# Splitting the first slab, running slabs one unit ahead of a scan, and reordering cached values in a one-core decoder step

## What was changed

The token input loses its zero padding (640 to 544 columns). The first slab is loaded, rounded and subtracted in two halves, between the parts of the tokens. The loads of decays for the first two scan steps no longer wait for the store of the new convolution state, which comes after them. One slab unit is done ahead of the scan, so that every step does the units that came half a step later, and the last step has none behind it. The convolution's first three taps wait for the padding alone; the last one waits for GpSimd's copies of the new state too. The cached values are summed in the order 0, 1, 3, 4, 5, 6, 2, 7, and a wait for al_done is added in the scan's evacuation.

```diff
 LN_EPS, RMS_EPS = 1e-5, 1e-6
 
 SLAB = 1024
+HALF = SLAB // 2
 RING = 4
 TMP = 576
 UP3, UP4 = SEQ + 2 + NSEQ * (LS + 2), SEQ + 3 + NSEQ * (LS + 3)
...
 NBLK = NB0 + NOV
 W1S, W2S = KT * D, FF // P * D
 SKIP = 2048
+V_ORDER = (0, 1, 3, 4, 5, 6, 2, 7)
 
 
 C_ID, C_TRI, C_STRI, C_SUF, C_ONE = 0, 128, 256, 384, 512
...
         cvprev = place("cvprev", [P, CT, NSEQ, 3], F32, t0)
         cvnew = place("cvnew", [P, CT, NSEQ + 1, 3], F32, t0 + 2304)
 
-        xraw = place("xraw", [P, KT, TPAD], F32, r_m)
+        xraw = place("xraw", [P, KT, T], F32, r_m)
         wdt = place("wdt", [P, KT + 1, HEADS], F32, t0 + 15392)
         dtb = place("dtb", [P, 2, HEADS], F32, t0 + 5920)
         sp = place("sp", [P, 6, TT * HEADS], F32, t0 + 6176)
...
                 sp_.dma_start(xraw[:, 2 * c:2 * c + 2], A["xT"][:, 2 * c:2 * c + 2]).then_inc(x_in[c], 16)
 
             load_x(0)
-            load(0)
+            sp_.dma_start(raw[:, 0, 0:HALF], A["slabs"][0][:, 0:HALF]).then_inc(raw_half, 16)
             load_x(1)
+            sp_.dma_start(raw[:, 0, HALF:SLAB], A["slabs"][0][:, HALF:SLAB]).then_inc(raw_in[0], 16)
             load_x(2)
             load_x(3)
             load(1)
...
                     load(RING + m, i, 4)
 
 
-            sp_.wait_ge(pads, 2 * N_X)
-            sp_.dma_start(A["cvnew"], cvnew[:]).then_inc(stored, 16)
-
             sp_.wait_ge(dt_v, 3)
             sp_.dma_start(A["acs"], acsT[:]).then_inc(acs_st, 16)
             sp_.wait_ge(acs_st, 16)
-            sp_.wait_ge(stored, 16)
-            sp_.wait_ge(x_lo, 4)
+            sp_.wait_ge(x_lo, 5)
+            sp_.wait_ge(dt_mm, 1)
 
             def load_bc(it):
                 g, c = divmod(it, CHUNKS)
...
 
             load_bc(0)
             load_bc(1)
+            sp_.wait_ge(pads, 2 * N_X)
+            sp_.dma_start(A["cvnew"], cvnew[:]).then_inc(stored, 16)
+            sp_.wait_ge(stored, 16)
             load_ef(1)
             for it in range(STEPS):
                 b = S0["S"] + 2 * it
...
 
             def first_unit():
 
-                pe.wait_ge(w_lo, RING + 1)
                 for kk in range(KT):
+                    if kk == KT // 2:
+                        pe.wait_ge(w_lo, RING + 1)
                     if kk % 2 == 0:
-                        pe.wait_ge(x_lo, kk // 2 + 1)
+                        pe.wait_ge(x_lo, kk // 2 + 2)
                     for m, (w, x) in enumerate(((wh, xh), (wh, xl), (wl, xh))):
                         for half in range(2):
                             r = nc.tensor.matmul(ps[:, half, 0:HT], w[:, 0, kk * P:kk * P + P], x[:, kk, half * HT:half * HT + HT],
...
 
             pe.wait_ge(dt_v, 3)
             pe.wait_ge(dt_a, 4)
+            slab_unit(S0["S"], U0["S"], xh, xl)
             for it in range(STEPS):
                 g, c = divmod(it, CHUNKS)
                 b, u, at_ = S0["S"] + 2 * it, U0["S"] + 2 * it, slice(c * P, c * P + P)
...
                         r = nc.tensor.matmul(ps[:, 7, j * P:j * P + P], hT[:, g % 2, j * P:j * P + P], cT,
                                              start=True, stop=True)
                 r.then_inc(pe_a, 1)
-                slab_unit(b, u, xh, xl)
+                slab_unit(b + 1, u + 1, xh, xl)
                 pe.wait_ge(mready, it + 1)
                 pe.wait_ge(btok_ready, it + 1)
                 for h in range(HG):
...
                                      xdt[:, h * HD:h * HD + HD], Mt[:, it % 2, h], start=True, stop=True)
                 pe.wait_ge(xdtd_ready, it + 1)
                 nc.tensor.matmul(ps[:, 4, :], btok[:], xdtd[:], start=True, stop=True).then_inc(pe_b, 1)
-                slab_unit(b + 1, u + 1, xh, xl)
+                if it + 1 < STEPS:
+                    slab_unit(b + 2, u + 2, xh, xl)
 
 
             def sample_in(g):
...
                     slot = {0: 2, 1: 0, 2: 1, 7: 2}[b]
                     pe.wait_ge(Z[f"kvb_in{slot}"], 16 * ({0: 1, 7: 2}.get(b, NSEQ // 2 + 1)))
                     values = kv[slot][:]
-                pe.wait_ge(Z["s_own"], 2 * NSEQ + b + 1)
+                pe.wait_ge(Z["s_own"], 2 * NSEQ + n_ + 1)
                 vb = values.rearrange("p (m n) -> p m n", m=2)
                 for h in range(MH):
                     for m in range(2):
-                        r = nc.tensor.matmul(ps[SAMP * h:SAMP * h + SAMP, 4, 0:MHD], Pm[:, b % 2, m, h],
-                                             vb[:, m, h * MHD:(h + 1) * MHD], start=b == 0 and m == 0, stop=b == NSEQ - 1 and m == 1)
+                        r = nc.tensor.matmul(ps[SAMP * h:SAMP * h + SAMP, 4, 0:MHD], Pm[:, n_ % 2, m, h],
+                                             vb[:, m, h * MHD:(h + 1) * MHD], start=n_ == 0 and m == 0, stop=n_ == NSEQ - 1 and m == 1)
                 r.then_inc(Z["kvb_used"], 1)
 
             for k in range(KT):
...
 
             def high_x(c):
                 act.wait_ge(x_in[c], 16)
-                nc.scalar.activation(xh[:, 2 * c:2 * c + 2], xraw[:, 2 * c:2 * c + 2, 0:T], ACT.Copy).then_inc(x_hi, 1)
+                nc.scalar.activation(xh[:, 2 * c:2 * c + 2], xraw[:, 2 * c:2 * c + 2], ACT.Copy).then_inc(x_hi, 1)
 
             high_x(0)
-            split(0)
-            for c in range(1, 4):
+            act.wait_ge(raw_half, 16)
+            nc.scalar.activation(wh[:, 0, 0:HALF], raw[:, 0, 0:HALF], ACT.Copy).then_inc(x_hi, 1)
+            high_x(1)
+            act.wait_ge(raw_in[0], 16)
+            nc.scalar.activation(wh[:, 0, HALF:SLAB], raw[:, 0, HALF:SLAB], ACT.Copy).then_inc(w_hi, 1)
+            for c in range(2, 4):
                 high_x(c)
             split(1)
 
...
                 if r < 6:
                     if r == 5:
                         act.wait_ge(Z["spill"], 32 * (2 * k + 1))
+                    if r == 1 and k:
+                        act.wait_ge(Z["al_done"], 2 * k)
                     if r == 2 and k:
                         act.wait_ge(Z["spill"], 32 * 2 * k)
                     evacuate(b, u, ACT.Copy)
...
             W = TT * HEADS
 
             def low_x(c):
-                dve.wait_ge(x_hi, c + 1)
-                v.tensor_tensor(xl[:, 2 * c:2 * c + 2], xraw[:, 2 * c:2 * c + 2, 0:T], xh[:, 2 * c:2 * c + 2].bitcast(F32),
+                dve.wait_ge(x_hi, c + 2 if c else 1)
+                v.tensor_tensor(xl[:, 2 * c:2 * c + 2], xraw[:, 2 * c:2 * c + 2], xh[:, 2 * c:2 * c + 2].bitcast(F32),
                                 ALU.subtract).then_inc(x_lo, 1)
 
             low_x(0)
-            low(0)
-            for c in range(1, 4):
+            dve.wait_ge(x_hi, 2)
+            v.tensor_tensor(wl[:, 0, 0:HALF], raw[:, 0, 0:HALF], wh[:, 0, 0:HALF].bitcast(F32), ALU.subtract).then_inc(x_lo, 1)
+            low_x(1)
+            dve.wait_ge(w_hi, 1)
+            v.tensor_tensor(wl[:, 0, HALF:SLAB], raw[:, 0, HALF:SLAB], wh[:, 0, HALF:SLAB].bitcast(F32), ALU.subtract).then_inc(w_lo, 1)
+            for c in range(2, 4):
                 low_x(c)
             low(1)
 
...
                 slot, out, n_ = tmp[:, m % RING], cv[:, m % 2, 0:UP4 - 3], UP4 - 3
                 w = lambda k: wcv[:, m, k:k + 1] if i is None else wcv[:, ds(ix(m, i, 4), 1), k]
                 dve.wait_ge(evac, ix(m + 3, i, 4))
-                dve.wait_ge(pads, 2 * m + 2 if i is None else i * 8 + 2 * m + 2)
+                dve.wait_ge(pads, 2 * m + 1 if i is None else i * 8 + 2 * m + 1)
                 dve.wait_ge(silu_done, ix(m + 1, i, 4))
                 c_.done(v.tensor_scalar(out, slot[:, 3:3 + n_], w(3), w(4), ALU.mult, ALU.add))
                 for k in (2, 1):
                     c_.sync()
                     c_.done(v.scalar_tensor_tensor(out, slot[:, k:k + n_], w(k), out, ALU.mult, ALU.add))
                 c_.sync()
+                dve.wait_ge(pads, 2 * m + 2 if i is None else i * 8 + 2 * m + 2)
                 v.scalar_tensor_tensor(out, slot[:, 0:n_], w(0), out, ALU.mult, ALU.add).then_inc(tmp_free, 1)
                 low(m + 2, i, 4)
 
...
             def own_q(b):
                 own(Qm[:, b % 2], q[:, :, SEQ:T], b, b - 1)
 
-            def own_p(b):
-                own(Pm[:, b % 2].rearrange("p m h t -> p (m h) t"), PTs[:].rearrange("p m h t -> p (m h) t"), b, NSEQ + b - 1)
+            def own_p(n_):
+                buf, src = (ap.rearrange("p m h t -> p (m h) t") for ap in (Pm[:, n_ % 2], PTs[:]))
+                if n_ >= 2:
+                    old = LS * V_ORDER[n_ - 2]
+                    dve.wait_ge(Z["kvb_used"], NSEQ + n_ - 1)
+                    c_.done(v.memset(buf[:, :, old:old + LS], 0.0))
+                at_ = slice(LS * V_ORDER[n_], LS * V_ORDER[n_] + LS)
+                v.tensor_copy(buf[:, :, at_], src[:, :, at_]).then_inc(Z["s_own"], 1)
 
             dve.wait_ge(tmp_free, RING + U0["M"])
             c_.done(v.memset(Qm[:], 0.0))
```

More of the change, by code:

```diff
@@ L299, in build @@
         raw_in = [sem(f"raw_in{i}") for i in range(RING)]
+        raw_half = sem("raw_half")
         w_hi = sem("w_hi")
@@ L916, in sample_scores, with sample_values @@
```

(5 more changed lines are left out.)

## What the kernel has to compute

```python
def decoder_layer(l, x, mem_k, mem_v, sc_prev, cv_prev, h_prev):
    mix, ... = token_mixers(x, mem_k, mem_v, sc_prev, cv_prev, h_prev, ...)
    x = layer_norm(ALPHA * x + mix, ln1_g[l], ln1_b[l])
    ffn = hier_moe(x.reshape(b * L, D_MODEL), ...)
    x = layer_norm(ALPHA * x + ffn, ln2_g[l], ln2_b[l])

def token_mixers(x, mem_k, mem_v, sc_prev, cv_prev, h_prev, ...):
    proj = x @ w_in                     # then split into sc_b, sc_c, sc_x, z, xbc, dt_raw, q, gate_logits
    u = sc_c * sc_x
    v, sc_new = causal_depthwise_conv(u, sc_prev, w_sconv)
    y_a = (sc_b * v) @ w_sconv_out
    xbc_c, cv_new = causal_depthwise_conv(xbc, cv_prev, w_ssd_conv)   # 4 taps
    xbc_c = jax.nn.silu(xbc_c + b_ssd_conv)                           # xs, B and C
    y_s, h_new = ssd_chunked_scan(xs, dt, a, bm, cm, h_prev)          # 4 chunks x 4 groups for the prompt
    y_b = gated_rmsnorm(y_s + d_skip * xs, z, norm_w) @ w_ssd_out
    probs = softmax(q . mem_k / sqrt(256))                            # 4 heads, 256 memory tokens
    y_m = (probs . mem_v) @ w_mem_out
    return (g0 * y_a + g1 * y_b + g2 * y_m) @ w_o, sc_new, cv_new, h_new
```

## The kernel as it stood

| | us |
|---|---|
| median of 3 runs (1619.64 to 1622.9) | 1622.62 |
| the profiled execution's own time | 1620.36 |
| its span in the trace | 1618.5 |
| PE busy (share of the span) | 1485.6 (92%) |
| DVE busy | 692.0 (43%) |
| ACT busy | 454.4 (28%) |
| ScalarE copy wh<-raw of a slab (L1159), mean, x152 | 1.055 |
| VectorE subtraction wl<-raw,wh of a slab (L1590), mean, x152 | 1.221 |
| idle time of TensorE before expert matmuls (L1082), ended by weight loads | 63.4 |

### Profiler output for the unedited kernel

How to read it: one execution, slowest core, us unless ns; L and a number is a source line. 1 busy time by engine, 2 the same in 40 slices (tenths; PEclk the granted TensorE clock), 3 DMA queues, 4 the chain that set the end, 5 groups by cost and what they waited for, 6 DMA issues and landing times.

```text
span 1618.5 us, 34670 instructions
## 1 busy us (share of the span) xinstructions
PE 1485.6 (92%) x14388; PEld 1190.9 (74%) x14388; DVE 692.0 (43%) x1226; ACT 454.4 (28%) x873; POOL 170.7 (11%) x356
## 2 busy tenths in 40 slices
PE   7999899999999999999999979958978787897897
PEld 7999799999988999999988769744534343443442
DVE  4766576675789572233444325562111011111115
ACT  4533545445222451123343333111100000010000
POOL 0000000000000000000000000003423232333320
PEclk9999999999999999999999999978989899999998
DMA  5222435434548322262355443775999999999994
GB/s 210 66 91 78 128 115 165 141 101 143 182 154 298 116 80 102 82 216 89 126 194 186 184 195 102 283 326 224 419 423 422 422 419 422 391 407 421 419 398 171
DMA packets 86705, 368.64 MB, mean 228 GB/s; under 512 B 14280, under 2 KB 37520, under 8 KB 71568
## 3 DMA queue, kind: packets, MB, share of 16 engines
q1 hardware_dynamic: 80432, 357.76, 58.2%
q0 software_dynamic: 6144, 8.95, 1.5%
HBM read 345.20 MB, written 29.31 MB: 231 GB/s over the span
## 4 chain that ended last, share of the span: by engine, by line
PE 71%; DMA 18%; DVE 6%; ACT 2%; issue 2%; SPq 1%; POOL 0%; DVEq 0%; POOLq 0%; ACTq 0%
PE ps L624 34%; DMA arena<-in_w 16%; PE ps L1082 8%; PE ps L765 5%; PE ps L1101 4%; PE ps L978 3%; PE ps L870 3%; PE ps L852 3%; PE ps L717 1%; PE ps L714 1%; DVE cv L1651 1%; DMA kv<-in_vc 1%; PE ps L881 1%; PE ps L1066 1%; DVE wl L1590 1%
## 5 line engine op out<-in xcount | busy, mean ns | idle before, releaser
L1082 PE MATMUL ps<-arena,xT 128*32 128x256 f32 x4096 | 256.8, 403 | 64.0 <-DMA arena<-in_w 63.4
L1590 DVE TENSOR_TENSOR wl<-raw,wh 128x1024 fp32r<-128x1024 f32 x152 | 184.6, 1221 | 166.6 <-ACT wh L1159 166.3
L1082 PEld LDWEIGHTS ps<-arena,xT 128*32 128x32 f32 x4096 | 132.2, 115 | 164.2 <-issue 48.4
L624 PE MATMUL ps<-xh,wh 128*128 128x272 f32 x1136 | 244.8, 297 | 6.0 <-DVE wl L1590 6.0
L624 PE MATMUL ps<-xh,wl 128*128 128x272 f32 x1136 | 235.0, 288 | 0.0
L624 PE MATMUL ps<-xl,wh 128*128 128x272 f32 x1136 | 234.2, 288 | 0.0
L624 PEld LDWEIGHTS ps<-xh,wh 128*128 128x128 f32 x1136 | 179.3, 188 | 17.7 <-issue 13.2
L624 PEld LDWEIGHTS ps<-xl,wh 128*128 128x128 f32 x1136 | 178.4, 188 | 0.0
L624 PEld LDWEIGHTS ps<-xh,wl 128*128 128x128 f32 x1136 | 177.4, 189 | 0.0
L1159 ACT ACTIVATE wh<-raw 128x1024 fp32r<-128x1024 f32 x152 | 159.1, 1055 | 38.9 <-PE ps L978 20.8
L2233 DVE TENSOR_TENSOR hbuf<-sg,ps 128x128 f32<-128x128 f32 x64 | 18.4, 288 | 310.2 <-ACT sg L1459 310.2
(11 more groups left out here) (404 smaller groups left out, 2338.0 us busy)
## 6 DMA issues: line engine op xcount, KB each, us to landing
arena<-in_w SPq DMA_DIRECT2D x96, 2048.0 KB, 30.2
raw<-in_slabs SPq DMA_DIRECT2D x152, 512.0 KB, 4.3
bc<-acs_dram SPq DMA_DIRECT2D x16, 512.0 KB, 5.8
hs<-in_h SPq DMA_DIRECT2D x16, 512.0 KB, 5.0
out_h_sample<-hs SPq DMA_DIRECT2D x16, 512.0 KB, 4.5
kv<-in_kT SPq DMA_DIRECT2D x8, 1024.0 KB, 4.8
kv<-in_vc SPq DMA_DIRECT2D x4, 1024.0 KB, 7.8
kvx<-in_vc SPq DMA_DIRECT2D x2, 2048.0 KB, 12.2
```

The source lines that it names most:

```text
L624: r = nc.tensor.matmul(ps[:, 2 * (ub % 2) + half, 0:HT], w[:, s, col], x[:, koff + kk, half * HT:half * HT + HT], start=first and kk == 0 ...
L1082: r = nc.tensor.matmul(ps[QS * c:QS * c + QS, 2, 0:2 * FQ], xT[:, s, kk % 2, kk // 2 * QS:kk // 2 * QS + QS], arena[:, at_:at_ + 2 * FQ], ...
L1590: v.tensor_tensor(wl[:, s], raw[:, s], wh[:, s].bitcast(F32), ALU.subtract).then_inc(w_lo, 1)
```

## Expected

TensorE was taken to set the pace, each part worth the wait it ends less the wait it makes. Start 0.8, convolution 3.2, scan net 4.0 and values 3.5 sum to 11.5 us: 1611 us, 1605 to 1617 in 8 of 10 cases.

## Measured

New time over old: 0.996, so close to no change.

The changed kernel takes 1615.66 us (median of 8 runs, 1612.73 to 1617.19), the kernel before 1621.65 us (8 runs beside it): a ratio of 0.996, 95% interval 0.995 to 0.9971, or 6.0 us less. It is faster and inside the range, but the gain is about half of the 11.5 us that were summed up. The profiled execution of it (1612.73 us, span 1610.5) was the fastest of its eight, so the two traces are 8.0 us apart.

What follows compares the result with a forecast made beforehand.

Steps and rivals of the forecast that it cites:

- Start: TensorE's first wait of 8.6 us: half the first copy and subtraction and a smaller input load leave its path, about 0.8 us.
- Convolution: TensorE's 6.0 us of waits for slabs' low parts: convolution starts some 0.5 us sooner, covering small waits; 3.2 us taken.
- Scan entry: TensorE's 7.7 us wait for the first Mt: earlier decays and a 6 us slab ahead remove all of it.
- A microsecond late in every step: Scan steps, low parts needed one unit sooner: VectorE and ScalarE a microsecond late in all 16 costs 16 us, giving 1627 us.
- End of the scan: Before the samples' M_s products: two slabs of 6 us left instead of three, so TensorE waits some 3.7 us.
- Values: Cached values: only batches 2 and 7 left after batch 2 lands; about 3.5 us of the 5.1 us wait saved.
- the experts shift as a whole: Experts behind the dense part: they begin with weight loads issued when it ends, so should shift as a whole.

## Review

### Why the prediction was right in sign and nearly twice too large

**The main cause of the outcome.** The change takes 6.0 us off, and by the traces they come from three places: shorter waits for low parts during the convolution (2.8 us), the cached values (3.4 us, 2.65 of them the new order alone) and an earlier start (0.7 us). The scan, which was to give 4 us, gave nothing: it gained 8.66 us at its entry and lost 9.37 us at its end. One unit of slab work (6.02 us) was moved from the end of the scan to its start. That helped to end a wait of 7.67 us at the entry, but the unit had covered another one at the end: TensorE now stands for 6.75 us before the samples' first products with their decays M_s, and runs some 5.7 us behind that at the lower clock. With ScalarE's split of the next slab and its exponents put ahead of its wait for the last spill (a store to DRAM), and nothing else changed, that wait was 0 and the kernel took 1607.69 us instead of 1615.66. With the moved unit put back alone it took 1612.06 us. So as the change stands, the moved unit costs more than it brings: 3.6 us by the medians and 2.75 us at the samples' states in the traces, of which one trace of that run kept 0.26 us to the end of the dense part.

**Start (0.8 us forecast): 0.74 us.** The first matmul comes at 7.86 instead of 8.60 us. Right in size, in part by luck: half of a mean copy and half of a mean subtraction, which were to leave the path, come to 1.1 us by themselves, and what the smaller load adds was not measured alone.

**Convolution (3.2 us): 2.8 us.** The scan's first work begins 3.55 us earlier, 0.74 of which are the start. VectorE began each tile 0.4 us sooner, where 0.5 was forecast. With the convolution's first tap waiting for GpSimd's copies of the state again, the scan began 2.98 us later and the waits for low parts rose from 2.0 to 5.9 us. Right in cause and size, though 3.2 was a chosen share of the 6.0 us of waiting and not a sum.

**Scan entry (7.7 us): 8.66 us.** The wait for the first decays went wholly. The two products behind it, in the kernel before, ran at a granted clock of 0.50:

```profile
182.82 1.98 PE L714 MATMUL ps<-Mt,xdt 128*64 128x128 f32 x16 [7.67 <-DVE Mt L1728]
184.73 2.08 PE L717 MATMUL ps<-xdtd,btok 128*128 128x512 f32 x2
```

Now they take 1.09 and 1.13 us, at 1.00. From the first of them to the next unit's second pair of matmuls it took 4.09 us before and takes 3.15; these 0.94 us are most of what 8.66 has over the wait of 7.67. In the next step the same stretch takes 2.24 us: most of the difference is a new wait of 0.68 us, in which that unit stands until ScalarE has copied an earlier one out of PSUM. All four kernels with the moved unit have this wait, the one without it has not. Earlier decays without the moved unit leave 4.86 us of waiting. Right, and a little more.

**A microsecond late in every step (the way to a slower kernel): did not come.** The lead is 12.21 us in step 1 and 12.21 us in step 15. VectorE and ScalarE had the low parts in time, one unit sooner than before.

**End of the scan (3.7 us given back): 9.37 us. This is the step that failed.** The mechanism was named, the size was not. It was summed up as 12 us from the last step's product to the exponent of M_s and 5 us behind it, against two units of 6 us. These figures give 5 us; 3.7 holds only with 1.3 us of other matmuls between the units, which the sum did not name. Measured from the same product's end (414.45 us), the exponent ended 13.5 us later and the masking 20.2 us later, while TensorE was ready after 13.5 us. Of the missing 3 us, 1.4 are the last spill, from whose issue to ScalarE's start 5.0 us passed instead of 3.6; it landed after 4.7 us in two more runs with the moved unit and after 3.5 us in the run without it, and why is not shown. Another 1.3 us are a table load that the sum had left out. The other 2.6 us are matmuls at the lower clock behind the wait, which no term had. A shorter way lay in the trace of before:

```profile
439.02 0.41 DVE L1815 TENSOR_TENSOR M_s<-M_s,cbm_s 32x256 f32<-32x256 f32 x1 [0.15 <-DVE xdtd_s L1810]
```

```profile
440.06 0.65 PE L737 MATMUL ps<-M_s,xdt_s 32*64 32x32 f32 x16
```

The masking ended at 439.43 us and TensorE came for it at 440.06. With 0.63 us of slack, taking 6.02 us of work away costs 5.4 us by this count, and with the spill's 1.4 us that is 6.8, where 6.75 was measured.

The Trainium skill, on the page "ScalarE: Activation LUTs", section "What ACT_TABLE_LOAD costs", gives about 1.28 us for such a load and some 1.38 us of drain besides. The trace agrees with the load (1.28 us); it starts 0.02 us after the exponent's end, and no drain shows there, so the 1.3 us go by the trace.

**Values (3.5 us): 3.4 us, by another sum.** Two things were as forecast: the products of the last two batches (a batch is one sample's cached values), each released when its batch landed, began 2.49 us apart (2.5 forecast), and the others ran ahead of them. The order brought 4.66 us up to the next slab unit, more than the forecast, and 1.24 us went again behind it, which the forecast did not have: the unit ran at the lower clock (0.63 granted in the 4 us behind 946 us, 1.00 before the change). So the close figure is partly luck. With the old order put back in the changed kernel, the values took 3.95 us more, the next unit ran at the full clock, and the dense part ended 2.65 us later, its lead ahead of the values taken off. That is the order alone; the other 0.77 us of the 3.42 is that batch 2 was waited for 4.28 us in that run and 5.05 us in the kernel before. In the times of that run (1616.08 us) this is below what the measurement tells apart, so its size rests on the traces.

**The sum.** 0.74 + 2.81 + 8.66 - 9.37 + 3.42 = 6.26 us; the expert weights start 6.29 us earlier and the medians are 6.0 us apart. That the experts shift as a whole held as far as their scatter lets one see: they took 554.0 to 558.3 us in all six profiles, and the two that began earliest took longest. The measured 1615.66 us lies 1.3 us inside the slow end of the range of 1605 to 1617 us: its width took up the 5.7 us by which the end of the scan was mis-sized.

### What to carry to other kernels

Work that runs ahead at the entry of a pipelined stage is missing at its end: read there, before moving it, how long the consumer's operand has been ready when it is asked for (here 0.63 us), and count what is taken away against that. When a wait appears, look at the order of the in-order engine on its chain: here ScalarE stood for a store that only a later copy of its own needed, and a split that others needed waited behind; putting it ahead took the kernel from 1615.66 to 1607.69 us. A wait of TensorE can cost its own length and the matmuls at the lower clock behind it (here 6.75 and 2.6 us), so count both.

### What the runs showed of the hardware

The long wait cost more than its length. After 6.75 us of idling TensorE ran at a granted clock of 0.50 from 434.6 to 440.4 us, some 2.6 us of lost time. Transfers were nearly as busy at the same place with the split ahead of the spill (DMA share 0.92), where no wait stood before the matmuls, and the clock was 1.00; so it is not they that slowed them. The Trainium skill, on the page "TensorE: Matmul & The Clock Gate", section "Part 1: The HAM clock gate", names 1.2 GHz as the idle and 2.4 GHz as the busy level, and the two levels in these windows (0.50 and 1.00) agree.

Shorter gaps had different prices. Behind the values the gaps just before the slab unit were alike in all six kernels (about 0.55 and 1.03 us). Where one or two waits of 0.4 to 1.7 us lay among the value products, the clock in the 4 us behind was lower: 0.63 granted in the changed kernel, 0.50 in the one without the moved unit, 0.58 with the split ahead of the spill, 0.50 with the old convolution wait. Where the value products had run for 7 us without a stop (old order, two kernels) it was 1.00. What in these waits decides is not shown.

The executions of one kernel lie 4 to 8 us apart (1612.73 to 1617.19 us for the changed one, 1616.21 to 1624.6 us for that with the old convolution wait), more than most parts of this change are worth. Inside the dense part the traces repeat more closely: three kernels that are alike up to there began the scan's first step at 170.24, 170.68 and 170.82 us. So parts of 2 to 4 us were read there, place against place.
